# Sample attention with 32-column stationaries that alternate between column groups, V as the moving operand, and one transpose of the result per head

### Which function is being tuned?

```
z     = q @ k_all.T * scale             # q: 16 rows of each of 8 streams; k_all: 512 cached + 16 new
beta  = sigmoid(z);  keep = 1 - beta
A[t,s] = beta[t,s] * prod over s<j<t of keep[t,j]
o     = A @ v_all                       # v_all: 512 cached + 16 new
y_s   = silu(z_s) * o
```

### Which lines change?

Only the samples' steps change.

- Streams are taken in the order `BATCHES`, in four pairs (0,2), (1,3), (4,6), (5,7). `bank_s` has four groups of 32 partitions, two streams in each; the two streams of a pair belong to different groups.
- `cache_scores` runs once a pair: for each of 4 chunks of 128 cached keys, one matmul a stream in turn. The stationary is 32 columns wide (16 of them zero), the output is 32 partitions of `bank_s`, the moving operand 128 columns. That is 8 float32 matmuls a pair where there were 2.
- `cache_values` runs once a pair, ahead of a slot's other steps instead of among them. The stationary is 32 columns of A, the moving operand a tile of V (128 columns), and the output 32 partitions by 128 columns of `bank_s`: 8 float32 matmuls a pair, and once a head one of 128 columns by 128 for the new tokens of all streams, where there were 10 of 16 moving columns a pair.
- The result now has rows of tokens: in slot 9 DVE copies it once to `o_samples_rows`, PE transposes it once (`turn_o`), and ACT copies it once. The eight copies of 16 columns go.
- ACT's copy of the samples' A (L1223, 128x512) becomes two of half the elements, and POOL's fill of `q_block_diagonal` becomes two. The plan has 37 turns a head instead of 44. SP waits for a pair's values, not for each stream's.

```diff
+BATCHES = [0, 2, 1, 3, 4, 6, 5, 7]
+def q_rows(b):
+    return 32 * (b // 2), 64 * (b // 2) + 32 * (b % 2)
...
-        if slot > SAMPLE_UNIT and slot < UNITS:
-            after += [("v", 2 * (slot - SAMPLE_UNIT - 1)), ("v", 2 * (slot - SAMPLE_UNIT - 1) + 1)]
+        if slot == UNITS:
+            after.append(("o", 0))
...
+            def next_values(p):
+                if p + 1 < PAIRS or nxt:
+                    hold(sp, val_ok, PAIRS * h + p + 1)
+                    for s in range(2):
+                        load_v(h if p + 1 < PAIRS else h + 1, (2 * p + 2 + s) % NB)
...
-        def cache_scores(h, plan, b):
-            if b == 0:
-                pe.wait_ge(qbd_ok, h + 1)
-            pe.wait_ge(t_out, turn_bank(h, plan, ("k", b))[0] + 1 + 2)
-            pe.matmul(c.bank_s[:, 0:PAST], qbd[:, b * P:(b + 1) * P], kt[:, b % 2, :],
-                      start=b == 0, stop=b == NB - 1).then_inc(kq_ok, 1)
+        def cache_scores(h, plan, p):
+            if p == 0:
+                pe.wait_ge(qbd_ok, h + 1)
+                pe.wait_ge(osr_ok, h)
+            pe.wait_ge(t_out, turn_bank(h, plan, ("k", 2 * p + 1))[0] + 1 + 2)
+            for n in range(PAST // P):
+                for s in range(2):
+                    b = BATCHES[2 * p + s]
+                    r, q = q_rows(b)
+                    mm = pe.matmul(c.bank_s[r:r + 32, n * P:(n + 1) * P], qbd[:, q:q + 32], kt[:, s, n * P:(n + 1) * P],
+                                   start=b % 2 == 0 and n == 0, stop=b % 2 == 1 and n == PAST // P - 1)
+            mm.then_inc(kq_ok, 1)
...
-            pe.matmul(bank[:, 0:DS], v[:, par, SAMPLE_TILE, :], ats[:, PAST + b * DS:PAST + (b + 1) * DS],
-                      start=True, stop=False)
-            for n in range(PAST // P):
-                mm = pe.matmul(bank[:, 0:DS], vc[:, b % 2, n, :], ats[:, n * P + b * DS:n * P + (b + 1) * DS],
-                               start=False, stop=n == PAST // P - 1)
-            mm.then_inc(t_full, 1)
+            if p == 0:
+                pe.matmul(c.bank_s[:, 0:P], ats[:, 8 * P:9 * P], v[:, par, SAMPLE_TILE, :], start=True, stop=False)
+            for s in range(2):
+                pe.wait_ge(v_in[s], 16 * (PAIRS * h + p + 1))
+            for n in range(PAST // P):
+                for s in range(2):
+                    b = BATCHES[2 * p + s]
+                    r, q = q_rows(b)
+                    mm = pe.matmul(c.bank_s[r:r + 32, 0:P], ats[:, 2 * P * n + q:2 * P * n + q + 32], vc[:, s, n, :],
+                                   start=False, stop=b % 2 == 1 and n == PAST // P - 1)
+            mm.then_inc(val_ok, 1)
+        def turn_o(h, plan):
+            num, bank = turn_bank(h, plan, ("o", 0))
+            pe.wait_ge(osr_ok, h + 1)
+            pe.wait_ge(t_out, num + 1)
+            pe.transpose(bank[:, 0:P], osr[:, :], c.ident[:, :]).then_inc(t_full, 1)
...
+                if SAMPLE_UNIT < slot < UNITS:
+                    cache_values(h, par, plan, slot - SAMPLE_UNIT - 1)
...
-                a, n = (PAST, P) if items == ["new"] else (0, PAST)
-                act.activation(ats[:, a:a + n], bank[:, 0:n], ACT.Copy).then_inc(t_out, 1)
+                for odd in range(2):
+                    mm = act.activation(wide[:, :, odd, odd * DS:odd * DS + DS], turned[:, :, odd, :], ACT.Copy)
+                mm.then_inc(t_out, 1)
...
+                if slot == UNITS:
+                    dve.wait_ge(val_ok, PAIRS * h + PAIRS)
+                    dve.tensor_copy(osr[:, :], c.bank_s[:, 0:P]).then_inc(osr_ok, 1)
```

More of the change, by code:

```diff
@@ L679 @@
 FIRST_P, NPROJ = TILES + 1, TILES + 3
[L680 removed]
+FIRST_T, NT, NGROUPS = TILES, 37, 14
+BATCHES = [0, 2, 1, 3, 4, 6, 5, 7]
+PAIRS = NB // 2
+def q_rows(b):
+    return 32 * (b // 2), 64 * (b // 2) + 32 * (b % 2)
 def width(u):
@@ L738, with turn_plan @@
 Y_AGAIN = {3: [0], 4: [1, 2], 5: [3], 6: [4], 7: [5, 6]}
-def turn_plan(nxt):
+def turn_plan(nxt, par):
     order = [step for slot in range(UNITS + 1) for part in slot_steps(slot, nxt) for step in part]
     assert not nxt or len(order) == NT
-    return {key: n for n, key in enumerate(order)}
+    return {key: (n, (NT * par + n) % 2) for n, key in enumerate(order)}
 def attention(c, d, buf, front_stored, following):
@@ L765, in attention @@
     cache_v = d["cache_v"][0].rearrange("b (n p) h d -> b p n h d", p=P)
-    plans = {True: turn_plan(True), False: turn_plan(False)}
+    plans = {(nxt, par): turn_plan(nxt, par) for nxt in (True, False) for par in range(2)}
     wz, w3, w3h, w3l, bias3, gain, qk, v = buf.wz, buf.w3, buf.w3h, buf.w3l, buf.bias3, buf.gain, buf.qk, buf.v
@@ L798, in turn_bank @@
     def turn_bank(h, plan, key):
-        n = plan[key]
-        return FIRST_T + NT * h + n, c.bank_t[n % 2]
+        n, side = plan[key]
+        return FIRST_T + NT * h + n, c.bank_t[side]
     def proj_bank(h, par, n):
@@ L876, in head, with next_k @@
         def head(h, par, pairs, nxt, nxt2):
-            plan = plans[nxt]
-            def next_cache(kind, load, b):
+            plan = plans[nxt, par]
+            def next_k(b):
                 if b + 2 < NB or nxt:
-                    hold(sp, t_full, turn_bank(h, plan, (kind, b))[0] + 1)
-                    load(h if b + 2 < NB else h + 1, (b + 2) % NB)
+                    hold(sp, t_full, turn_bank(h, plan, ("k", b))[0] + 1)
+                    load_k(h if b + 2 < NB else h + 1, (b + 2) % NB)
+            def next_values(p):
[3 more added lines that the diff above has]
+                        load_v(h if p + 1 < PAIRS else h + 1, (2 * p + 2 + s) % NB)
             for slot in range(UNITS):
                 if slot <= 3:
-                    next_cache("k", load_k, 2 * slot)
-                    next_cache("k", load_k, 2 * slot + 1)
+                    next_k(2 * slot)
+                    next_k(2 * slot + 1)
                 if slot == 0 and nxt2:
@@ L907, in head @@
                 if slot > SAMPLE_UNIT:
-                    for b in range(2):
-                        next_cache("v", load_v, 2 * (slot - SAMPLE_UNIT - 1) + b)
+                    next_values(slot - SAMPLE_UNIT - 1)
                 if slot and nxt:
@@ L956, in head @@
             pool.wait_ge(t_out, FIRST_T + NT * h + 1)
-            hold(pool, kq_ok, NB * h + 2)
-            pool.tensor_copy(qbd[:, :].rearrange("p (b w) -> p b w", w=P + DS)[:, :, 0:DS],
-                             qk[:, par, 0, SAMPLE0:TOK].rearrange("p (b j) -> p b j", j=DS)).then_inc(qbd_ok, 1)
+            hold(pool, kq_ok, PAIRS * h + 1)
+            for odd in range(2):
+                mm = pool.tensor_copy(qbd[:, :].rearrange("p (t o w) -> p t o w", o=2, w=32)[:, :, odd, odd * DS:odd * DS + DS],
+                                      qk[:, par, 0, SAMPLE0:TOK].rearrange("p (t o j) -> p t o j", o=2, j=DS)[:, :, odd, :])
+            mm.then_inc(qbd_ok, 1)
             if nxt:
@@ L979, in gpsimd @@
         pool.memset(qbd[:, :], 0.0).then_inc(half_ok, 1)
-        pool.wait_ge(half_ok, 2)
+        pool.memset(ats[:, :], 0.0).then_inc(half_ok, 1)
+        pool.wait_ge(half_ok, 3)
         split_qkv_lo(0)
@@ L1135, in head @@
                         turn_a(h, par, plan, u, step[2])
-                    elif step[0] == "v":
-                        cache_values(h, par, plan, step[1])
+                    elif step[0] == "o":
+                        turn_o(h, plan)
                     else:
@@ L1146, in head @@
                 if slot <= 3:
-                    cache_scores(h, plan, 2 * slot)
-                    cache_scores(h, plan, 2 * slot + 1)
+                    cache_scores(h, plan, slot)
             if nxt:
@@ L1221, in copy_a @@
             if u == SAMPLE_UNIT:
-                a, n = (PAST, P) if items == ["new"] else (0, PAST)
-                act.activation(ats[:, a:a + n], bank[:, 0:n], ACT.Copy).then_inc(t_out, 1)
+                if items == ["new"]:
+                    act.activation(ats[:, 8 * P:9 * P], bank[:, 0:P], ACT.Copy).then_inc(t_out, 1)
+                    return
+                wide = ats[:, 0:8 * P].rearrange("p (t o w) -> p t o w", o=2, w=32)
+                turned = bank[:, 0:PAST].rearrange("p (t o j) -> p t o j", o=2, j=DS)
+                for odd in range(2):
+                    mm = act.activation(wide[:, :, odd, odd * DS:odd * DS + DS], turned[:, :, odd, :], ACT.Copy)
+                mm.then_inc(t_out, 1)
                 return
@@ L1230, in copy_a, with copy_o @@
             act.activation(at[:, gg % 2, a:len(items) * P], bank[:, a:len(items) * P], ACT.Copy).then_inc(t_out, 1)
-        def copy_o(h, plan, b):
-            num, bank = turn_bank(h, plan, ("v", b))
+        def copy_o(h, plan):
+            num, bank = turn_bank(h, plan, ("o", 0))
             act.wait_ge(t_full, num + 1)
-            act.activation(ot[:, SEQ + b * DS:SEQ + (b + 1) * DS], bank[:, 0:DS], ACT.Copy).then_inc(t_out, 1)
+            act.activation(ot[:, SEQ:LIVE], bank[:, 0:P], ACT.Copy).then_inc(t_out, 1)
         def z_sigmoid(h, n, number):
```

(4 more changed lines are left out.)

36 lines of the change are left out of this document (19 added, 17 removed).

### What does the profiler show before the change?

One profiled execution on the slowest core, in us unless ns is written; L12 is line 12 of the kernel. 1 busy time (PEld: TensorE's weight loads), 2 busy tenths in 40 slices (PEclk: granted clock), 3 DMA queues, 4 the chain that ended last, 5 costly groups with the idle time before them and its releaser, 6 DMA issues.

```text
span 1838.3 us, 28271 instructions
## 1 busy us (share of the span) xinstructions
PE 1802.0 (98%) x10445; PEld 1696.6 (92%) x10445; DVE 562.2 (31%) x912; ACT 518.2 (28%) x1265; POOL 364.3 (20%) x324
## 2 busy tenths in 40 slices
PE   8999999999999999999999999999999999899998
PEld 7999999998999999888988898888989888799998
DVE  5333333323000000133342434324243433454311
ACT  6221212221111111243342434324243433422111
POOL 3121212211121221330211203021121200331211
PEclk9999999999999999999999999989999999889999
DMA  4111111111222212422232323213232122434344
GB/s 154 46 46 34 34 46 46 45 35 36 72 83 68 79 63 83 129 74 68 64 97 75 96 61 101 61 58 96 74 100 61 49 61 68 136 126 146 86 111 126
DMA packets 227898, 142.23 MB, mean 77 GB/s; under 512 B 8150, under 2 KB 220710, under 8 KB 227804
## 3 DMA queue, kind: packets, MB, share of 16 engines
q1 hardware_dynamic: 227804, 140.94, 25.9%
HBM read 112.98 MB, written 27.93 MB: 77 GB/s over the span
## 4 chain that ended last, share of the span: by engine, by line
PE 96%; DMA 1%; issue 1%; ACT 1%; SPq 1%; DVE 0%; POOL 0%; DVEq 0%; ACTq 0%; POOLq 0%
PE bank_p L70 21%; PE bank_p L71 20%; PE bank_p L72 20%; PE bank_o L1088 6%; PE bank_z L1040 4%; PE bank_t L1101 3%; PE bank_s L1060 3%; PE bank_o L71 3%; PE bank_o L70 3%; PE bank_o L72 3%; PE bank_t L1077 2%; PE bank_t L1053 2%; PE bank_z L71 1%; PE bank_z L70 1%; PE bank_z L72 1%
## 5 line engine op out<-in xcount | busy, mean ns | idle before, releaser
L70 PE MATMUL bank_p<-x_hi,w_hi 128*128 128x384 f32 (+1 forms) x1024 | 349.9, 342 | 5.0 <-ACTq L551 4.3
L71 PE MATMUL bank_p<-x_lo,w_hi 128*128 128x384 f32 (+1 forms) x1024 | 347.6, 339 | 0.0
L72 PE MATMUL bank_p<-x_hi,w_lo 128*128 128x384 f32 (+1 forms) x1024 | 347.4, 339 | 0.0
L153 POOL TENSOR_TENSOR w_lo<-w_raw,w_hi 128x1024 fp32r<-128x1024 f32 x56 | 139.5, 2490 | 557.0 <-ACT w_hi L148 557.0
L70 PE MATMUL bank_p<-wqkv_hi,x_hi 128*128 128x384 f32 (+1 forms) x640 | 226.3, 354 | 4.0 <-DVE v_rows L1326 4.0
L71 PE MATMUL bank_p<-wqkv_lo,x_hi 128*128 128x384 f32 (+1 forms) x640 | 217.7, 340 | 0.0
L72 PE MATMUL bank_p<-wqkv_hi,x_lo 128*128 128x384 f32 (+1 forms) x640 | 217.7, 340 | 0.0
L70 PEld LDWEIGHTS bank_p<-x_hi,w_hi 128*128 128x128 f32 x1024 | 193.2, 189 | 7.2 <-POOL w_lo L153 4.6
L72 PEld LDWEIGHTS bank_p<-x_hi,w_lo 128*128 128x128 f32 x1024 | 193.1, 189 | 0.0
L71 PEld LDWEIGHTS bank_p<-x_lo,w_hi 128*128 128x128 f32 x1024 | 193.1, 189 | 0.0
L1343 DVE TENSOR_TENSOR_SCAN one_minus_beta<-one_minus_beta 128x1040 f32<-128x1040 f32 (+8 forms) x72 | 108.0, 1500 | 66.9 <-ACT one_minus_beta L1192 66.3
(11 more groups left out here) (204 smaller groups left out, 3146.3 us busy)
## 6 DMA issues: line engine op xcount, KB each, us to landing
w_raw<-in_w_in SPq DMA_DIRECT2D x48, 512.0 KB, 3.8
cache_k_rows<-in_cache_k SPq DMA_DIRECT2D x64, 256.0 KB, 3.0
cache_v_rows<-in_cache_v SPq DMA_DIRECT2D x64, 256.0 KB, 3.0
wqkv_raw<-in_w_in SPq DMA_DIRECT2D x24, 512.0 KB, 5.3
m_part_scratch<-gates_out SPq DMA_DIRECT2D x8, 576.0 KB, 2.8
gate_scratch<-gates_out SPq DMA_DIRECT2D x8, 576.0 KB, 2.8
gate_s<-gate_scratch SPq DMA_DIRECT2D x8, 576.0 KB, 3.9
m_part<-m_part_scratch SPq DMA_DIRECT2D x8, 576.0 KB, 4.9
```

What stands on the lines that cost most here:

```text
L70: pe.matmul(out, lh(k), rh(k), start=k == 0, stop=False)
L71: pe.matmul(out, lh(k), rl(k), start=False, stop=False)
L72: mm = pe.matmul(out, ll(k), rh(k), start=False, stop=k == KC - 1)
L153: pool.tensor_tensor(self.lo[:, s, :, :], self.raw[:, s, :, :], self.hi[:, s, :, :].bitcast(F32), ALU.subtract).then_inc(self.lo_ok, 1)
```

### How long did it take before?

| | |
|---|---|
| device time, median of 3 runs | 1832.09 us (1826.91 to 1832.8) |
| span of the profiled execution | 1838.3 us, 6.2 us above that median |
| granted TensorE clock, mean over the span | 0.972 |
| PE busy | 1802.0 us, 98% of the span |
| DVE, ACT, POOL busy | 562.2, 518.2, 364.3 us |
| the eight heads | from 799.6 to about 1624 us of the span |

### What was predicted before the run?

PE, busy 98% of the span, was taken as the bound. Savings of 56.8 us (seven heads' calls), 20.4 (clock falls) and 12 (last head) sum to 89.2, from the median 1832.1 to 1743 us; range 1729 to 1796.

### Did it help?

Faster: a run takes 2.6% less time than it did.

The changed kernel takes 1784.33 us in the median of 4 runs (1783.38 to 1786.4), the kernel before 1832.44 in the runs beside it (1826.91 to 1844.48). The ratio is 0.974, with a 95% interval of 0.970 to 0.978: faster, by 48 us where 89 were forecast. The profiled execution has a span of 1784.6 us against 1838.3, at a mean clock of 0.986 against 0.972.

The account below looks back on a forecast made before the run.

Parts of the forecast that it names:

- no overlap: Rival for scores and values calls: two column groups do not stream at once; 1790 us, 1820 if falls stay; chance 0.25.
- Going into narrow columns and back. I take nothing.: Entering and leaving narrow stationaries around the 64 calls on PE was priced at nothing.
- Its other bound, 25 us: Alternative price for going in and out of narrow columns on PE: 64 calls x 0.39 us.
- I take the lower bound, 0.914.: Scores or values call on PE: two column groups stream at once, 0.914 us a call; upper bound 1.72.
- Costs I take as nothing.: ACT's split copy of A, DVE's one copy, POOL's second copy and moved waits: taken as covered by other work.
- 15.76 us a head: PE time of the old scores and values that the change removes in each head.
- The twelve falls go: 20.4 us.: Twelve 3.4 us clock falls to 0.50 in heads 1 and 3 to 7 disappear, saving 20.4 us.
- The last head: 12 saved.: Last head's 34.2 us low-clock stretch shrinks to 22: DVE's 18 plus about 4 of V or y waits.
- Rival 3: PE drains in and out of each call, as for 16 rows: 25 us less gain, 1768 us; chance 0.07.
- the fourth rival: PE drains at each change of column group inside every call, 0.2 us each: 1887 us; chance 0.04.

Follow-up runs that it names:

- the run with halved calls: Changed kernel with each values call cut in two, two tiles of V ahead of a slot's other steps and two behind: 1794.28 us, ratio 0.978.
- The run with V early: Changed kernel, last head loading its second and fourth pair of V streams into cached-K buffers, each asked for one values call sooner: 1780.32 us, ratio 0.973.
- the run with y early: Changed kernel, last head asking for the stored y of earlier heads about one slot ahead of ACT's split: 1781.36 us, ratio 0.972.
- both early: Changed kernel with V's pairs and the reload of y early in the last head, plus next head's rows ahead of the values call: 1776.23 us, ratio 0.970.

### Why the prediction came out as it did

The direction, the overlap and the clock were right, and the time lies within the range. That is luck in part: the range reached that far up for the case of no overlap, which is ruled out, and the likeliest value of 1743 us was 41 too low. Of that, 6 us is the step from span to median: the forecast took off 6.2 us by which the kernel before's span lay above its median, and the new span lies at its own. This step goes with the clock. The profiled execution before had a mean clock of 0.972; 33 others of the same kernel, beside the experiments, had 0.968 to 0.985, 0.979 in the median, and by and large the lower it was the longer they took (1820.78 us at 0.985, 1847.34 at 0.970). So the twelve falls were counted in an execution with more low stretches than most. The other 35.5 us stand between the sum of 89.2 and the 53.7 by which the span fell:

- **"Going into narrow columns and back. I take nothing."** This is the step that failed. A call's way in and out costs 0.28 us by the rows at 804 to 806 us, 0.30 by the run with halved calls: 64 x 0.28 = 18 us (16 if a values call, with a transpose behind it, is put at the 0.23 of its own single starts). Its other bound, 25 us, was nearer than nothing. I let one row without a wait outvote a row with one, and did not see that it differed in type as well as in shape. The Trainium skill (page "TensorEngine Tiling (Array Packing)", Key Properties) says that changing the tiling mode drains TensorE; the trace of after agrees, with 0.09 us at each end and a load left bare, and the meta projection agrees in plain float32 and not in float32r.
- **"I take the lower bound, 0.914."** Right for what it priced: the last start of a call stands 0.795 us behind its first, and with the last stream's 0.109 that is 0.90. The Trainium skill (page "TensorE: Matmul & The Clock Gate", Part 3: Packing small matmuls) lets column groups run at once; here two do, for 1.9 times, in the order that alternates, and in the other order only in part.
- **"Costs I take as nothing."** Two of them were 0.9 us a head, 6.3 in seven heads: the scores call that waits for the cached K of both streams (0.54), which the prediction did not name, and the next head's rows in slot 9 (0.36), of which it said that the projection there covers them. Joining two streams in one call also joined their waits.
- **The old cost, "15.76 us a head"**, was a little too high. The 1.11 us of a stream's values is the distance of two ends in the chain; from start to start two streams take 2.15, 8.60 a head for 8.88: 0.28 a head, 2 us in seven. The scores' 1.72 holds.
- **"The twelve falls go: 20.4 us."** Right: they went, and with the order turned around they stayed away. At the loop edges heads 2 to 5 lost 4.4 us against before: PE stood idle for 2.79 and 3.93 us instead of 2.39 and 2.20, and the stretch at 0.50 was 6.83 us instead of 3.41. The run with V early, with the same instructions there, showed 3.41 at both, and the run with y early 3.41 at one and none at the other; it varies from execution to execution, and I can't lay it to the change.
- **"The last head: 12 saved."** It was 3.7. With 2.3 for its own ways in and out taken off (they are in the 18), 6 us are missing. I had named V's and y's waits and put them at 4 us beside DVE's 18. They stand one behind the other: with V early, PE's other waits took its place; with y early, V's wait grew; with both early the last head was 4.8 us shorter.
- The front and the tail gained 1 us net. These terms make 34 to 36 us, so that little of the 35.5 stays open.

Rival 3, the drain in and out (1768 us), was the right mechanism and got 0.07. With its price at 0.28 instead of 0.39 it makes half of the 35.5 us; the new waits, the last head and the loop edges make most of the rest, and it had none of these. The rival of no overlap had 1790 us near the measured time by another way; the pieces of 1.00 us and the eight instructions in the first 0.44 us rule it out. In the fourth rival 15.76 / 8 is 1.97, not 1.93; nothing hangs on it.

### What carries over to other kernels?

Price a change of the stationary's shape at both of its ends and on its neighbours: read when the next load starts, not how long the narrow instructions last. Put narrow calls next to each other, or next to another narrow shape, before making any of them shorter; three such moves a head gave 0.5 us here. Where two calls become one, list what each waited for: the new one begins when the later of the two is there. And where a stage waits for two transfers on one queue, test them together: each alone showed nothing that could be told from no change in that stage.

### What did the hardware show that I had not expected?

- A 16-column stationary in float32r was loaded beside the running matmul, 0.003 us behind its start; the same one in plain float32 only 0.20 us behind it, once PE was empty.
- Two column groups overlap only within a short look ahead: with eight instructions of one group ahead of eight of the other, the second group began 0.006 us behind the fifth of the first, in all 64 calls.
- With shorter scores alone the clock stood lower: fourteen falls in seven heads of the profiled execution instead of twelve, behind values and weighing that had not changed, and 0.9715 for 0.977 in the median of the runs.
- The loop's branch holds PE up: in the trace it lasted 3.97 us on PE's sequencer at the first edge and 4.94 at the second, PE stood idle for 2.79 and 3.93 with nothing to wait for but issue, and towards the end of that the clock fell to 0.50 for 6.83 us (in other runs 3.41, once not at all).
